# A second square of seven products in a down stage, one in retention's output projection, and where retention's angles and row sums are computed

### Which function is being tuned?

```python
def swiglu(x, w_gate, w_up, w_down):          # four times; inner width 2816
    return (silu(x @ w_gate) * (x @ w_up)) @ w_down

def retention(h, positions, w_in, gn_gain, w_out):      # once, in layer 0
    q, k, v, g = split(h @ w_in, ...)                   # 1024, 1024, 2048, 2048 columns
    q, k = rope(q, positions), rope(k, positions) * dk ** -0.5
    o = causal products of q, k, v with a decay for each of 4 heads
    o = group_norm(o) * gn_gain
    return (silu(g) * o) @ w_out                        # 2048 x 1024

h = h + 0.5 * rmsnorm(swiglu(rmsnorm(h, g[0]), ...), g[1])
h = h + rmsnorm(retention(rmsnorm(h, g[2]), ...), g[3])
h = h + 0.5 * rmsnorm(swiglu(rmsnorm(h, g[4]), ...), g[5])
```

### Which lines change?

Squares are no longer tied to a down stage but to a named output stage. down0 has the same two squares as the others (rows 8 and 6); `ret_out` gets one, of block rows 2 and 3. Its order of slots is written by hand. The shared bank there is `turn[1]`, the tile for its row sums `work[:, 1024:]`. The blocks for its T1 to T4 are loaded by GpSimd in the middle of the two roots of head 0; T1 and T3 are computed in head 2, T2 and T4 in head 3. In `ret_out` VectorE computes the raw row sums ahead of `weights(3)`, and their low part behind it. `angles()` and `sines()` go from the end of down0 into head 0 of retention. The load of `ret_out`'s post gain goes from ahead of the stage's slots to behind its thirteenth. Some tiles in `work` get other places.

```diff
+RW_S, RW_X0, RW_X1, RW_RY = (1024,), 7296, 7808, 0
-AW_FREQ, AW_ANGLE, AW_K, AW_KH, AW_POS, AW_POSF = 1536, 1792, 2048, 2304, 2816, 3072
-GW = 2688
+AW_FREQ, AW_POS, GW = 1024, 1152, 1408
+AW_ANGLE, AW_K, AW_KH, AW_POSF = 1792, 2048, 2304, 3072
...
-PAIRS = {0: [(8, "spare")], 1: [(8, "work"), (6, "spare")], 2: [(8, "work"), (6, "spare")], 3: [(8, "work"), (6, "spare")]}
+PAIRS = {"down0": [(8, "work"), (6, "spare")], "ret_out": [(2, "spare")], "down1": [(8, "work"), (6, "spare")],
+         "down2": [(8, "work"), (6, "spare")], "down3": [(8, "work"), (6, "spare")]}
...
+def square_order(name):
+    if name == "ret_out":
+        return [(0, 1), (1, 1), (4, 1), (5, 1), ("p1", 0), ("p3", 0), ("p6", 0), ("p2", 0), ("p7", 0), (0, 0), ("p5", 0),
+                ("p4", 0), (1, 0), (4, 0), (5, 0), (6, 0), (6, 1), (7, 0), (7, 1)]
...
-        ("ret_in", "in", 12, 4, 1, 0), ("ret_out", "out", 16, 0, 1, 1),
+        ("ret_in", "in", 12, 4, 1, 0), ("ret_out", *out("ret_out")),
...
@@ SP: out_weights @@
-                    if s == (4 if ph.f is None else ph.slots - ph.window - 1) and between:
+                    if s == 4 and between:
                         between()
+                    if s == ph.slots - ph.window - 1 and ph.square:
+                        load_post(name)
...
-            load_post("ret_out")
             out_weights("ret_out", ret_w_out[0], lambda: ret_constants(RH - 1))
...
@@ TensorE: square_out, in place of seven_down @@
-                    if (row, n) == (FI - 1, 1):
-                        pe.wait_ge(shared_added, 4 * f + 4)
+                    if n == 1 and s > last_half:
+                        pe.wait_ge(shared_added, 4 * at + 4)
+                    if n == 0 and t == 1:
+                        pe.wait_ge(shared_read, 5 * at + 3)
...
-                    if name in ("p6", "p7", "p5"):
-                        pe.wait_ge(shared_read, 5 * f + {"p6": 1, "p7": 2, "p5": 4}[name])
+                    if made in ("p6", "p7", "p5", "p2", "p4"):
+                        pe.wait_ge(shared_read, 5 * at + {"p6": 1, "p7": 2, "p5": 4, "p2": 1, "p4": 3}[made])
...
-            out_proj("ret_out", 2, y_hi, y_lo,
-                     {0: ret_out_first, 12: lambda: pe.wait_ge(y_lo_made, yb + 7),
-                      14: lambda: pe.wait_ge(y_lo_made, yb + 8)},
-                     {0: lambda: ret_scores(RH - 1), 2: lambda: ret_mix(RH - 1), 6: lambda: ret_turn_y(RH - 1)})
+            order = SQUARE_ORDER["ret_out"]
+            square_out("ret_out", 2, {0: ret_out_first, order.index((6, 0)): lambda: pe.wait_ge(y_lo_made, yb + 7),
+                                      order.index((7, 0)): lambda: pe.wait_ge(y_lo_made, yb + 8)},
+                       {0: lambda: ret_scores(RH - 1), 2: lambda: ret_mix(RH - 1), 6: lambda: ret_turn_y(RH - 1)})
...
@@ GpSimd: between the roots of retention's head 0 @@
                         rsqrt(gn_r[:, k % 2:k % 2 + 1], gn_mv[:, 2 * (k % 2) + 1:2 * (k % 2) + 2],
                               gn_tmp[:, k % 2:k % 2 + 1], 1.0, GN_EPS, mx["gn_r"])
+                        if k < 2:
+                            for m in (2 * k, 2 * k + 1):
+                                load_block("ret_out", ret_w_out[0], m)
...
@@ ScalarE: down0 @@
-                    seven_copies(ph)
-                    if ph.f == 0:
-                        sines()
...
@@ ScalarE: retention, per head @@
                 split_to(s0 + 16)
+                if hd == 0:
+                    sines()
                 if hd:
                     ret_y_hi(hd - 1)
                 ret_gates(hd, 0)
...
             def ret_late():
-                split_to(PHASES["ret_out"].slot0 + RING + 5)
-                ret_y_hi(RH - 1)
+                high_sums("ret_out", 0)
+                square_copies("ret_out", lambda: ret_y_hi(RH - 1))
...
@@ VectorE: down0 @@
-                    seven_sums(ph)
-                    if ph.f == 0:
-                        angles()
...
@@ VectorE: retention, per head @@
                 split_to(s0 + 14)
+                if hd == 0:
+                    angles()
                 qk_sums(hd)
                 if hd:
                     ret_y_lo(hd - 1)
                 rope(hd)
                 split_to(s0 + 16)
+                if hd >= RH - 2:
+                    for step in (2 * (hd - 2), 2 * (hd - 2) + 1):
+                        weight_sum("ret_out", step)
                 if hd < RH - 1:
                     split_to(s0 + 20)
...
             def ret_late():
+                raw_sums("ret_out", 0)
                 weights(RH - 1)
+                low_sums("ret_out", 0)
                 split_to(PHASES["ret_out"].slot0 + RING + 2)
                 finish(RH - 1)
-                split_to(PHASES["ret_out"].slot0 + RING + 5)
-                ret_y_lo(RH - 1)
+                square_adds("ret_out", lambda: ret_y_lo(RH - 1))
```

More of the change, by code:

```diff
@@ L125, with pairs_at @@
[L125 to L132, removed]
+SQUARE_AT = {name: k for k, name in enumerate(PAIRS)}
+PAIR_BEFORE = {name: sum(len(PAIRS[g]) for g in list(PAIRS)[:k]) for k, name in enumerate(PAIRS)}
+KEPT_ROW = {name: FI - 3 if name.startswith("down") else None for name in PAIRS}
+def pairs_at(home, name):
+    return sum(any(h == home for _, h in PAIRS[g]) for g in list(PAIRS)[:SQUARE_AT[name] + 1])
@@ L148, in seven_order, with each @@
-    return order + [(r, 0) for r in free if (r, 0) not in order] + [(FI - 1, 0), (FI - 1, 1)]
-SEVEN_ORDER = {f: seven_order(f) for f in PAIRS}
+    def each(made):
+        return [(made, i) for i in range(len(rows))]
+    order = [(r, 1) for r in free] + each("p1") + [("p3", 0)] + each("p6") + [("p3", 1)] + each("p7") + each("p2") + each("p5")
+    order += [("p4", 0), (0, 0), ("p4", 1), (1, 0)]
+    return order + [(r, 0) for r in free[2:]] + [(FI - 1, 0), (FI - 1, 1)]
+SQUARE_ORDER = {name: square_order(name) for name in PAIRS}
@@ L206, in make_plan @@
         for s in range(p.slots):
[L207 to L209 removed]
+            if p.square and summed(SQUARE_ORDER[p.name][s]):
+                made, pair = SQUARE_ORDER[p.name][s]
+                sums_order[slot + s] = (p.name, pair, LEFT[made])
             else:
@@ L849, in out_proj, with square_out @@
                     part(s, 1)
[L851 to L856, removed]
+            def square_out(name, b, waits, hooks):
+                ph = PHASES[name]
+                order = SQUARE_ORDER[name]
+                at = SQUARE_AT[name]
                 ws = ph.slots - ph.window
-                shared = turn[3]
+                shared = shared_bank(name)
                 banks = [sums[(ph.group0 + g) % BANKS] for g in range(4)]
+                last_half = max(s for s, (made, _) in enumerate(order) if made == "p3")
                 def plain_part(s, t):
@@ new lines, in low_sums, with square_adds @@
+            def low_sums(name, pair):
+                at = scratch(name)[0][pair]
+                dve.wait_ge(s_hi_made, PAIR_BEFORE[name] + pair + 1)
+                dve.tensor_tensor(row_sums(pair, 1), work[:, at:at + 1024], row_sums(pair, 0).bitcast(F32),
+                                  ALU.subtract).then_inc(s_lo_made, 1)
+            def square_adds(name, between=None):
+                base, order, at = PHASES[name].slot0, SQUARE_ORDER[name], SQUARE_AT[name]
+                pairs = len(PAIRS[name])
+                banks = [sums[(PHASES[name].group0 + g) % BANKS] for g in range(4)]
+                first, second = (work[:, x:x + 512] for x in scratch(name)[1:3])
```

258 lines of the change are left out of this document (128 added, 130 removed).

### What does the profiler show before the change?

How to read it: one execution, slowest core, us unless ns; L and a number is a source line. 1 busy time by engine, 2 the same in 40 slices (tenths; PEclk the granted TensorE clock), 3 DMA queues, 4 the chain that set the end, 5 groups by cost and what they waited for, 6 DMA issues and landing times.

```text
span 1356.8 us, 19494 instructions
## 1 busy us (share of the span) xinstructions
PE 1352.3 (100%) x6923; PEld 1149.5 (85%) x6923; DVE 1061.8 (78%) x1232; ACT 754.3 (56%) x1025; POOL 158.9 (12%) x190
## 2 busy tenths in 40 slices
PE   9999999999999999999999999999999999999999
PEld 8888888888888888888888888888888888888887
DVE  6888877888668999777999754678999776577765
ACT  6454555444354447574446566654547665545674
POOL 1211010000012110121110011122110110002100
PEclk9999999999999999999999999999999999999999
DMA  8865647555647765648764654458665556545431
GB/s 262 261 200 186 217 139 247 195 174 182 201 134 260 236 211 168 208 150 288 235 204 172 219 186 142 157 163 270 219 202 198 196 171 202 181 165 183 159 125 63
DMA packets 188872, 262.20 MB, mean 193 GB/s; under 512 B 15579, under 2 KB 115971, under 8 KB 188803
## 3 DMA queue, kind: packets, MB, share of 16 engines
q1 hardware_dynamic: 184476, 246.50, 55.8%
q0 software_dynamic: 4032, 14.68, 3.2%
q10 hardware_dynamic: 295, 0.13, 0.0%
HBM read 260.20 MB, written 1.05 MB: 193 GB/s over the span
## 4 chain that ended last, share of the span: by engine, by line
PE 96%; DVE 2%; ACT 1%; POOL 0%; issue 0%; DVEq 0%; ACTq 0%; POOLq 0%
PE sums L937 13%; PE sums L641 13%; PE sums L643 13%; PE sums L642 13%; PE turn L937 11%; PE sums L944 7%; PE turn L944 6%; PE turn L641 2%; PE turn L643 2%; PE turn L642 2%; PE turn L795 1%; DVE w_lo L1964 1%; PE turn L897 1%; PE turn L896 1%; PE turn L895 1%; PE sums L897 1%
## 5 line engine op out<-in xcount | busy, mean ns | idle before, releaser
L1964 DVE TENSOR_TENSOR w_lo<-raw,w_hi 128x1024 fp32r<-128x1024 f32 x452 | 569.6, 1297 | 101.2 <-ACT w_hi L1445 99.6
L1445 ACT ACTIVATE w_hi<-raw 128x1024 fp32r<-128x1024 f32 x452 | 464.4, 1054 | 235.5 <-DMA raw<-in_ffn_w_up_dram 92.2
L937 PE MATMUL sums<-x_both,w_hi 128*128 128x512 f32 x768 | 183.6, 391 | 0.0
L937 PEld LDWEIGHTS sums<-x_both,w_hi 128*128 128x128 f32 x768 | 141.3, 188 | 27.5
L641 PE MATMUL sums<-w_hi,y_hi 128*128 128x512 f32 x398 | 156.9, 394 | 0.0
L641 PE MATMUL sums<-w_hi,x_both 128*128 128x512 f32 x392 | 155.4, 396 | 0.0
L643 PE MATMUL sums<-w_hi,y_lo 128*128 128x512 f32 x398 | 155.1, 390 | 0.0
L642 PE MATMUL sums<-w_lo,y_hi 128*128 128x512 f32 x398 | 155.0, 389 | 0.0
L643 PE MATMUL sums<-w_hi,x_both 128*128 128x512 f32 x392 | 152.9, 390 | 0.0
L937 PE MATMUL turn<-x_both,w_hi 128*128 128x512 f32 x640 | 152.7, 391 | 0.0
L642 PE MATMUL sums<-w_lo,x_both 128*128 128x512 f32 x392 | 152.6, 389 | 0.0
(11 more groups left out here) (304 smaller groups left out, 1864.4 us busy)
## 6 DMA issues: line engine op xcount, KB each, us to landing
raw<-in_ffn_w_gate_dram SPq DMA_DIRECT2D x175, 256.0 KB, 3.7
raw<-in_ffn_w_up_dram SPq DMA_DIRECT2D x175, 256.0 KB, 4.4
raw<-in_ffn_w_down_dram SPq DMA_DIRECT2D x162, 256.0 KB, 3.9
raw<-in_ret_w_in_dram SPq DMA_DIRECT2D x96, 256.0 KB, 3.9
raw<-in_conv_w_in_dram SPq DMA_DIRECT2D x64, 256.0 KB, 3.9
raw<-in_attn_w_in_dram SPq DMA_DIRECT2D x64, 256.0 KB, 3.9
raw<-in_sb_w_in_dram SPq DMA_DIRECT2D x48, 256.0 KB, 4.0
raw<-in_ret_w_out_dram SPq DMA_DIRECT2D x32, 256.0 KB, 3.8
```

Of the source, the lines that this page charges most:

```text
L937: pe.matmul(banks[:, fc, :], w_hi[:, (n0 + s - s0) % RING, c, fc * P:(fc + 1) * P], x_both[:, SC * s + c, :, :].rearrange("p h t -> p (h t ...
L1445: act.activation(w_hi[:, n % RING].rearrange("p c n -> p (c n)"), slot_source(n).rearrange("p c n -> p (c n)"), ACT.Copy).then_inc(hi_made, 1)
L1964: dve.tensor_tensor(w_lo[:, n % RING].rearrange("p c n -> p (c n)"), slot_source(n).rearrange("p c n -> p (c n)"), w_hi[:, n % RING].rearr ...
```

### What were the times without the change?

| what | value |
|---|---|
| median of 3 runs (lowest, highest) | 1358.76 us (1358.66, 1359.29) |
| the profiled execution: its own time, its span | 1358.57 us, 1356.8 us |
| TensorE busy | 1352.3 us of the span |
| VectorE busy | 1061.8 us |
| ScalarE, GpSimd busy | 754.3 us, 158.9 us |
| transfers | 193 GB/s mean |

### Faster or slower?

Change in run time: +0.17%.

The changed kernel takes **1361.15 us** (median of 20 runs, 1360.49 to 1362.19), the kernel before on the same chip 1358.84 (20 runs, 1358.26 to 1359.52). The ratio is 1.0017, 95% interval 1.0011 to 1.0024: 2.3 us slower, a difference clear of zero, yet less than the 0.2% that the forecast named as the least that counts. The forecast was 1360.7. The profiled execution of after is its fastest, 1360.49.

What follows compares the result with a forecast made beforehand. TensorE was taken to bound the kernel (busy throughout, 96% of the last chain). -2.72 + 2.5 + 1.5 + 0.7 = +2.0 us on 1358.57, plus 0.19 to the median, gave 1360.7; range 1357.8 to 1363.0.

Steps and rivals of the forecast that it cites:

- The matmuls: down0 and ret_out each lose 6 TensorE matmuls of 512 columns; 12 x 0.227 = -2.72 us.
- The first stall: Third slot of head 1's values: TensorE waits for ret_in+14's low part, late behind the angles; +2.5 us (2.2 to 2.8).
- The second stall: ret_mix(0): TensorE waits for weights(0), behind low parts of late-requested blocks ret_in+18 and +19; +1.5 us (0.9 to 1.9).
- requested 7.65 later, so landed 7.65 later: Head 0: reloads of ret_in+18 and +19 wait for low parts +14 and +15, so are requested 7.65 us later.
- The third stall: ret_mix(3): weights(3) stands behind two weight sums, low parts and row sums on VectorE; +0.7 us (0 to 1.1).
- The clock: Rival: TensorE's stops of 2.5 and 1.5 us bring its clock to 1.2 GHz; some 3 us more, 1363.7; chance 0.04.
- The angles gave nothing back in down0: Angles leaving down0 (18 instructions, 7.65 us) save nothing, since TensorE did not wait for them there.
- Only the first stall: Rival: reloads land early, or weights(0) and weights(3) fit; -2.72 + 2.5 is left, 1358.5; chance 0.13.
- the whole gain: Rival: no stall anywhere, so the 12 fewer matmuls count in full, 1356.0; chance 0.13.
- the slower rival: Rival: GpSimd's two loads between head 0's roots make TensorE wait at ret_turn_y(0); 1361.7, up to 1363.5; chance 0.18.

Runs made afterwards that it cites:

- after: The changed kernel, with all of the change made to the kernel before: 1361.15 us, median of 20 runs; its profiled execution 1360.49.
- the plain ret_out: The fastest kernel with ret_out as the kernel before has it, without square, loads, weight sums or row sums in retention: 1357.81 us.
- the move alone: The kernel before with only angles and sines moved from the end of down0 to retention's head 0, no square added: 1362.86 us.
- The dose of four instructions: The changed kernel with the first four of the angles' 18 instructions moved from head 0 into ffn_in0: 1359.51 us.
- the other execution: The changed kernel profiled once more, nothing altered: 1361.18 us.
- the experiment: The changed kernel with angles and sines back in down0, behind its square's additions and copies, both squares kept: 1360.56 us.
- The fastest kernel: The changed kernel with angles in three parts in ffn_in0, sines at the end of down0, all four ret_out weight sums in head 2: 1356.51 us.

### Why the prediction came out right

- **The matmuls: right.** 12 fewer, 1.36 a square. It shows as -1.30 behind down0 (from +0.05 ahead of it), and the plain ret_out gives 1.3 for the other.
- **The first stall: right.** 2.5 forecast, 2.55 found, 2.34 with the move alone. The dose of four instructions confirms the chain.
- **The second stall: the mechanism right, the size off.** Forecast 1.5 (0.9 to 1.9). It is 1.58 with the move alone, 0.79 in the profiled execution of after, 0 in the other. The step that failed is "requested 7.65 later, so landed 7.65 later": the shift of two landings was taken as exact. VectorE idled 1.12 + 1.82 = 2.94 ahead of these two low parts before the change and 2.40 after it; that is 0.54 of the 0.7 by which I was off, and the chain's start and TensorE's own lateness, 0.1 each, are the rest. Why the landings came sooner is not shown. Over the six profiled executions with angles in head 0 this idle time reaches from 2.17 to 3.20, but these are five kernels: the two of one kernel have 2.40 and 2.45. So 0 in the other execution is not a landing; there the fall of the clock made TensorE late. My bound allowed half a microsecond.
- **The third stall: right.** 0.7 forecast, 0.71 found.
- **Not in the sum: the restart.** Three waits at 0.11, 0.33 us. With it the profiled execution comes to -2.72 + 2.55 + 0.79 + 0.71 + 0.33 = +1.66, and with the +0.05 from ahead of down0 to the +1.71 of the transpositions. So +2.0 was close by luck in part: a second stall 0.7 too long, and 0.33 of restarts forgotten. The medians are 2.3 apart, and what lifts the median of the change over its profiled execution was in no term of mine.
- **The clock: priced too low as a chance.** I gave the fall 0.04, for want of any sign in the trace. Of the profiled executions with a wait of 2.3 us or more, it fell in four (waits 3.68, 2.98, 2.67 and 2.54) and not in two (2.55 and 2.34). By the Trainium skill (TensorE: Matmul & The Clock Gate, HAM oscillation) it falls behind idle gaps longer than three of these four; the prediction followed it. The measurement decides: it fell behind a wait of 2.54. By the mean granted clock of every run it fell in 6 of the 20 runs of the change, and in none of the 77 runs of the seven kernels here without a wait of 2.3 us. The price that I gave, 3 us, was too high: nine steps, eight of them at about 0.43, cost 1.6, and the second stall gives 0.9 of it back. In the change the fall is therefore no term of the result: the median without it is 1361.18.
- **"The angles gave nothing back in down0": right as a term, misleading as a reason.** I left it open what they would cost if they stayed. With two squares they cost a wait of 3.7, and in six of eleven runs the clock fell too. My expectation of the experiment failed by the same omission.
- **Only the first stall, the whole gain, the slower rival.** The whole gain needs the angles off VectorE's path in head 0: with them in the ffn stage it is 1356.5 in place of 1356.0. The two loads between the roots cost 0.96 us on VectorE, and nothing on TensorE.

### What carries over to other kernels?

Price a moved step where it lands, and again where it was, with the new neighbours of both places: these 7.65 us had room neither behind two squares nor in head 0, and did in the ffn stage, cut in three. A wait makes the blocks behind it late, so a second wait one buffer cycle later has to be looked for, with a bound as wide as the landings differ between variants (2.17 to 3.20 us of idle here). And where a reordering exposes a hand-over to another engine (1.12 us here), what stood between the two halves was cover and not delay.

### What was not expected of the hardware?

- Behind each wait of TensorE the second matmul starts 0.34 us after the first, not 0.227: 0.11 us per wait of a 512-column matmul, in every kernel here at the full clock. The same 0.34 stands behind the short transpositions in down0, where no wait is listed (before: starts at 137.16 and 137.50), so it need not be the wait itself.
- Behind 2.2 to 3.5 us of idle the granted clock fell to 1.2 GHz, for some 7 to 12 starts of 0.43 us, in four of six such executions. By the mean granted clock of each run it fell in 28 of the 60 runs of the kernels with such a wait. Two executions of one kernel with idle times of 2.38 and 2.39 us differ in it. In the execution with the loads moved the first six steps behind the wait were still at the full level and the fall came after them, in the one with the weight sums in head 2 the first five.
- A gain of 0.4 us made at 345 us was in part lost again at 1200 us (a start 0.66 behind the last in place of 0.42), where VectorE waited 2.44 us in front of a low part. The fastest kernel has the same stop, shorter (0.42).
